# Middle feed-forward networks start on Strassen tiles whose operand forms are built pair by pair in the stage before

### Which function is being tuned?

```python
for layer in range(DEPTH):
    h = h + 0.5 * swiglu(rms_norm(h, norm_ffn1[layer]), ...)
    h = h + mixer(rms_norm(h, norm_mix[layer]))
    h = h + 0.5 * swiglu(rms_norm(h, norm_ffn2[layer]), ...)
return rms_norm(h, norm_final)[:, N_META:]
```

### Which lines change?

f = 1 and 2 have no ordinary tiles any more (`LEADS = (2, 0, 0, 2)`); their weights for j = 0 and 1 are planned as Strassen tiles, and `lead` is not called for them. In the stage before, `block_high` and `block_low` are replaced for them by `pair_high` and `pair_low`, which make all seven forms from a pair of row tiles: B11 and T1 after the even tile, T2, T3, N4, B21 and B22 after the odd one. B12 isn't made. PE waits at j = 0 for each pair k of each form. The squares of these two networks use `up` as their only buffer and `rstd` for the sum, so that `squares` waits for the sum of the tile before; DVE sums a tile's square one tile later. The statistics come after the fourth product of j = 0, the broadcast after the seventh, `spread` at the start of j = 1.

```diff
-LEAD = 2
+LEADS = (2, 0, 0, 2)
@@ sums_of
+        if NORM_FFN.get(NORMS[i]) in EARLY:
+            return up, rstd
@@ GpSimd network
-            first = GU[f][0] + (6 if f in EARLY else 8)
+            first = GU[f][0] + 8
@@ ScalarE squares
-                ahead = 3 if NORMS[i] in NORM_FFN else 1
+                ahead = 3 if NORMS[i] in NORM_FFN and NORM_FFN[NORMS[i]] not in EARLY else 1
@@ ScalarE norm_tile
                 f = NORM_FFN[NORMS[i]]
-                block_high(f, m)
                 if f in EARLY:
+                    pair_high(f, m)
                     squares(i, m, m)
+                else:
+                    block_high(f, m)
...
+        def pair_high(f, m):
+
+            k, odd = divmod(m, 2)
+            g = gain[:, norm_of_ffn(f) * KD + m:norm_of_ffn(f) * KD + m + 1]
+            t2 = xf32[:, FORM_AT["T2"], k, :]
+            if odd:
+                A.activation(xf_hi[:, FORM_AT["B21"]:FORM_AT["B22"] + 1, k, :], two(h[:, m, :]), ACT.Copy, scale=g)\
+                    .then_inc(form_hi, 1)
+                act.wait_ge(form_added, pair_added_at(f, k, "N4"))
+                A.activation(xf_hi[:, FORM_AT["T2"]:FORM_AT["N4"] + 1, k, :],
+                             xf32[:, FORM_AT["T2"]:FORM_AT["N4"] + 1, k, :], ACT.Copy).then_inc(form_hi, 1)
+            else:
+                A.activation(xf_hi[:, FORM_AT["B11"], k, :], h[:, m, 0:TH], ACT.Copy, scale=g).then_inc(form_hi, 1)
+                act.wait_ge(form_added, pair_added_at(f, k, "T1"))
+                A.activation(t2, t2, ACT.Copy, scale=g).then_inc(t1_gained, 1)
+                act.wait_ge(t1_gained, GAINED_BEFORE[f] + k + 1)
+                A.activation(xf_hi[:, FORM_AT["T1"], k, :], t2, ACT.Copy).then_inc(form_hi, 1)
@@ ScalarE ffn
-            lead(f)
+            if f not in EARLY:
+                lead(f)
             for c, n_tiles in enumerate(CHUNKS):
-                for j in range(max(LEAD, CHUNK_AT[c]), CHUNK_AT[c] + n_tiles):
+                for j in range(max(LEADS[f], CHUNK_AT[c]), CHUNK_AT[c] + n_tiles):
...
-                    if not after_down:
+                    if j and not after_down:
                         silu(J - 1)
...
+                    if j == 0:
+                        act.wait_ge(sum_done, 7 * norm_of_ffn(f) + 7)
                     A.activation(up[:, C:W], banks[:, acc, 0:C], ACT.Copy).then_inc(copied, 1)
@@ VectorE
+        def pair_low(f, m):
+
+            i, (k, odd) = norm_of_ffn(f), divmod(m, 2)
+            g = gain[:, i * KD + m:i * KD + m + 1]
+            t1, t2 = FORM_AT["T1"], xf32[:, FORM_AT["T2"], k, :]
+            if f == 1:
+                dve.wait_ge(out_added, m + 1)
+            else:
+                dve.wait_ge(down_added, (f - 1) * KD + m + 1)
+            if odd:
+                dve.wait_ge(t1_gained, GAINED_BEFORE[f] + k + 1)
+                dve.wait_ge(form_ready, pair_form_at(f, k, "T1"))
+                V.scalar_tensor_tensor(t2, h[:, m, TH:T], g, t2, ALU.mult, ALU.subtract).then_inc(form_added, 1)
+                dve.wait_ge(form_added, pair_added_at(f, k, "T2"))
+                for name, tile in (("T3", m - 1), ("N4", m)):
+                    V.scalar_tensor_tensor(xf32[:, FORM_AT[name], k, :], h[:, tile, 0:TH],
+                                           gain[:, i * KD + tile:i * KD + tile + 1], t2,
+                                           ALU.mult, ALU.subtract).then_inc(form_added, 1)
+                dve.wait_ge(form_hi, pair_form_at(f, k, "B22"))
+                at = slice(FORM_AT["B21"], FORM_AT["B22"] + 1)
+                V.scalar_tensor_tensor(xf_lo[:, at, k, :], two(h[:, m, :]), g, as32(xf_hi[:, at, k, :]),
+                                       ALU.mult, ALU.subtract).then_inc(form_ready, 1)
+                dve.wait_ge(form_hi, pair_form_at(f, k, "N4"))
+                at = slice(FORM_AT["T2"], FORM_AT["N4"] + 1)
+                V.tensor_tensor(xf_lo[:, at, k, :], xf32[:, at, k, :], as32(xf_hi[:, at, k, :]),
+                                ALU.subtract).then_inc(form_ready, 1)
+                add_square(i, m - 1)
+            else:
+                V.tensor_tensor(t2, h[:, m, TH:T], h[:, m, 0:TH], ALU.subtract).then_inc(form_added, 1)
+                if m:
+                    add_square(i, m - 1)
+                dve.wait_ge(form_hi, pair_form_at(f, k, "B11"))
+                V.scalar_tensor_tensor(xf_lo[:, FORM_AT["B11"], k, :], h[:, m, 0:TH], g,
+                                       as32(xf_hi[:, FORM_AT["B11"], k, :]), ALU.mult, ALU.subtract)\
+                    .then_inc(form_ready, 1)
+                dve.wait_ge(form_hi, pair_form_at(f, k, "T1"))
+                V.tensor_tensor(xf_lo[:, t1, k, :], t2, as32(xf_hi[:, t1, k, :]), ALU.subtract)\
+                    .then_inc(form_ready, 1)
@@ VectorE ffn, j = 0 and 1
+                    if j == 1:
+                        spread(norm_before)
...
+                    if j == 0:
+                        variance(norm_before)
...
+                    if j == 0:
+                        diagonal(norm_before)
@@ VectorE, end of a network (f == 1) and of the output projection
             add_to_h(f, KD - 1).then_inc(down_added, 1)
-            if f != 2:
+            if f == 0:
                 weights_to(n)
             norm_tile(norm_after, KD - 1)
-            if f != 1:
+            if f == 1:
+                weights_to(n)
+                add_square(norm_after, KD - 1)
+            else:
                 variance(norm_after)
...
-            weights_to(WOUT[m] + 2)
+            if m < KD - 1:
+                weights_to(WOUT[m] + 2)
             norm_tile(norm_of("ffn2_0"), m)
             if m < KD - 1:
                 weights_to(WOUT[m] + 3)
+        weights_to(GU[1][0])
+        add_square(norm_of("ffn2_0"), KD - 1)
@@ TensorE product
                 for k in range(KP):
+                    if j == 0:
+                        pe.wait_ge(form_ready, pair_form_at(f, k, FORM_OF[q]))
@@ TensorE ffn
                     for q in range(7):
                         product(j, q)
+                        if j == 0 and q == 3:
+                            statistics(i)
+                    if j == 0:
+                        broadcast(i)
```

More of the change, by code:

```diff
@@ L970, in lead @@
             n0, n1, J = GU[f][0], GU[f][1], f * FF_TILES
-            early = f in EARLY
             weights_to(n0)
[L973 to L989, removed]
+            late_squares(f, 0, 4)
+            weights_to(n0 + 1)
+            late_squares(f, 4, KD)
+            t1_gain(f)
+            weights_to(n0 + 2)
+            form_high(f, "T1")
+            weights_to(n0 + 3)
+            form_high(f, "T2")
             weights_to(n1)
-            if early:
-                silu(J)
             weights_to(n1 + 1)
[L995 to L998, removed]
+            silu(J)
             weights_to(n1 + 2)
[L1000 to L1004, removed]
+            form_high(f, "T3")
+            act_form_high(J, "B11")
             weights_to(n1 + 3)
             form_high(f, "N4")
-            if not early:
-                act_form_high(J, "T1")
+            act_form_high(J, "T1")
         def end_square(D, step):
@@ L1376, in late_squares @@
         def late_squares(f, n0, n1):
-            if f not in EARLY:
-                for n in range(n0, n1):
-                    add_square(norm_of_ffn(f), n)
+            for n in range(n0, n1):
+                add_square(norm_of_ffn(f), n)
         def variance(i):
@@ L1533, in lead @@
                 n0, n1, J = GU[f][0], GU[f][1], f * FF_TILES
-                early = f in EARLY
                 weights_to(n0)
[L1536 to L1558, removed]
+                late_squares(f, 0, 3)
@@ L1560, in lead @@
+                t1_sum(f)
+                late_squares(f, 3, 6)
+                weights_to(n0 + 1)
+                late_squares(f, 6, KD)
+                weights_to(n0 + 2)
+                variance(norm_before)
+                t2_sum(f)
+                weights_to(n0 + 3)
+                diagonal(norm_before)
+                form_low(f, "T1")
                 weights_to(n1)
-                if early:
-                    plain_gate(0, J)
-                else:
-                    less_t2(f, "N4")
+                less_t2(f, "N4")
@@ L1645, in ending @@
                     end_scale(1, m)
-            lead()
+            early = f in EARLY
+            if not early:
+                lead()
             for c, n_tiles in enumerate(CHUNKS):
-                for j in range(max(LEAD, CHUNK_AT[c]), CHUNK_AT[c] + n_tiles):
+                for j in range(max(LEADS[f], CHUNK_AT[c]), CHUNK_AT[c] + n_tiles):
                     n0, J, t = GU[f][j], f * FF_TILES + j, j - CHUNK_AT[c]
@@ L1656, in ffn @@
                     plain, even, odd = kind_of(j - 1)
-                    if j == LEAD:
+                    if j == 1:
+                        spread(norm_before)
+                    if j and j == LEADS[f]:
                         plain_gate(j - 1, J - 1)
@@ L1666, in ffn @@
```

(24 more changed lines are left out.)

101 lines of the change are left out of this document (43 added, 58 removed).

### What does the profiler show before the change?

The page is one execution under the profiler, slowest core; times in us unless marked ns, Lnnn a source line. Parts: engine busy times, 40 slices in busy tenths (PEclk is TensorE's granted clock), DMA queues, the critical chain, the costliest instruction groups (busy, mean ns, idle before and its releaser), DMA issues.

```text
span 2430.1 us, 37452 instructions
## 1 busy us (share of the span) xinstructions
PE 2384.7 (98%) x13364; PEld 2337.8 (96%) x13364; DVE 1776.0 (73%) x3300; ACT 1272.8 (52%) x2408; POOL 393.6 (16%) x450
## 2 busy tenths in 40 slices
PE   8999999999899999999999999999999999999998
PEld 8999999999579999999999999999999999999997
DVE  7878878653745878778666877877655887887766
ACT  7555555531645555655545565555543565565553
POOL 1111111106001111111101111111102211111110
PEclk9999999999999999999999999999999999999998
DMA  5555555422004455555534555555421455556553
GB/s 155 121 123 123 126 124 122 107 92 73 18 27 96 92 122 128 116 122 122 119 97 88 122 122 122 122 122 122 102 79 40 120 122 122 124 125 128 124 119 116
DMA packets 144760, 265.18 MB, mean 109 GB/s; under 512 B 16448, under 2 KB 29120, under 8 KB 144448
## 3 DMA queue, kind: packets, MB, share of 16 engines
q1 hardware_dynamic: 92160, 167.34, 24.4%
q0 software_dynamic: 52416, 95.44, 23.4%
HBM read 259.44 MB, written 3.28 MB: 108 GB/s over the span
## 4 chain that ended last, share of the span: by engine, by line
PE 92%; DVE 3%; issue 2%; ACT 2%; DMA 0%; POOL 0%; SPq 0%; POOLq 0%; DVEq 0%; ACTq 0%
PE banks L2037 16%; PE banks L2038 16%; PE banks L2036 16%; PE banks L1950 13%; PE banks L2109 7%; PE banks L2110 7%; PE banks L2111 7%; PE banks L2055 5%; PE banks L1943 3%; PE banks L2238 1%; ACT xf_hi L899 1%; PE banks L2216 0%; DVE xf_lo L1311 0%; PE banks L1986 0%; PE banks L2204 0%
## 5 line engine op out<-in xcount | busy, mean ns | idle before, releaser
L2037 PE MATMUL banks<-xf_lo,w_hi 128*128 128x400 f32 (+2 forms) x2240 | 766.9, 342 | 0.0
L2036 PE MATMUL banks<-xf_hi,w_hi 128*128 128x400 f32 (+2 forms) x2240 | 764.6, 341 | 2.0 <-ACT p L1058 1.7
L2038 PE MATMUL banks<-xf_hi,w_lo 128*128 128x400 f32 (+2 forms) x2240 | 765.0, 342 | 0.0
L743 POOL DMA_DIRECT2D w_lo<-gate_up_dram x268 | 232.1, 869 | 1348.3 <-ACT w_lo L855 1341.7
L856 ACT ACTIVATE w_hi<-w_sum 128x512 fp32r<-128x512 f32 x464 | 286.0, 626 | 273.2 <-DVE w_sum L1249 130.9
L2036 PEld LDWEIGHTS banks<-xf_hi,w_hi 128*128 128x128 f32 x2240 | 420.2, 188 | 3.4 <-issue 3.4
L2038 PEld LDWEIGHTS banks<-xf_hi,w_lo 128*128 128x128 f32 x2240 | 422.4, 189 | 0.0
L2037 PEld LDWEIGHTS banks<-xf_lo,w_hi 128*128 128x128 f32 x2240 | 420.4, 188 | 0.0
L855 ACT ACTIVATE w_lo<-raw 128x512 fp32r<-128x512 f32 x364 | 228.3, 627 | 233.5 <-PE banks L2038 113.0
L856 ACT ACTIVATE w_hi<-raw 128x512 fp32r<-128x512 f32 (+2 forms) x492 | 291.3, 597 | 75.2 <-PE banks L1950 72.4
L1265 DVE TENSOR_TENSOR w_lo<-w_sum,w_hi 128x512 fp32r<-128x512 f32 x464 | 320.1, 690 | 9.6 <-ACT w_hi L856 9.6
(11 more groups left out here) (221 smaller groups left out, 3548.8 us busy)
## 6 DMA issues: line engine op xcount, KB each, us to landing
raw<-gate_up_dram SPq DMA_DIRECT2D x352, 256.0 KB, 5.0
w_lo<-gate_up_dram POOLq DMA_DIRECT2D x268, 256.0 KB, 5.9
raw<-down_dram SPq DMA_DIRECT2D x128, 256.0 KB, 4.6
w_lo<-down_dram POOLq DMA_DIRECT2D x96, 256.0 KB, 6.3
raw<-down_rest_dram SPq DMA_DIRECT2D x80, 192.0 KB, 2.4
raw<-w_in_dram SPq DMA_DIRECT2D x20, 256.0 KB, 3.2
raw<-w_fourier_dram SPq DMA_DIRECT2D x8, 576.0 KB, 3.7
raw<-w_out_dram SPq DMA_DIRECT2D x16, 256.0 KB, 3.1
```

The lines of the kernel that those rows point to most:

```text
L743: pool.dma_start(w_lo[:, n % NS, 0:u.cols], source(LOADS[u.of[u.kind]].what), accum_op=ALU.add).then_inc(low_made[n % NS], 16)
L2036: M.matmul(out, a_hi, b_hi, start=fresh and k == 0, stop=False, skip_group_check=True)
L2037: M.matmul(out, a_hi, b_lo, start=False, stop=False, skip_group_check=True)
L2038: ins = M.matmul(out, a_lo, b_hi, start=False, stop=k == KP - 1, skip_group_check=True)
```

### How fast was the old version?

| | us |
|---|---|
| runs, median (lowest, highest) | 2433.49 (2433.34, 2435.55) |
| profiled execution: span from the first to the last instruction | 2430.1 |
| PE busy with matmuls | 2384.7 (98%) |
| DVE busy | 1776.0 (73%) |
| ACT busy | 1272.8 (52%) |
| POOL busy | 393.6 (16%) |

### What happened to the run time?

The kernel needs nearly the same time, 0.31% more.

The changed kernel takes 2439.95 us (median of 12 runs), the kernel before beside it 2431.79 (12 runs): ratio 1.0031, 95% interval 1.0024 to 1.0038, or +7.5 us (+5.8 to +9.2) where +4.5 was forecast. The time lies in the range of 2432.5 to 2441.5; of the three cases it is *slower*, which had 0.38, and not the likeliest. (The prediction starts from an earlier median, 2433.49; single runs of the kernel before go from 2428 to 2436 here.) The profiled execution took 2440.37 us.

What follows compares the result with a forecast made beforehand. PE was taken as the bound, busy 98% of the span. Matmuls saved, two waits and two slow restarts summed as -8.75 + 5.3 + 4.8 + 2 x 1.6 = +4.5 us: from 2433.49 to 2438.0, range 2432.5 to 2441.5.

Steps and rivals of the forecast that it cites:

- slower: Rival: half clock after each network's restart costs 2.4 us instead of 1.6; +6.2 us, 2439.7; chance 0.38.
- The saving: Middle networks: 12 fewer matmuls for each of four tiles, 48 x 0.1823 = 8.75 us, 4.38 a network.
- The work beside the stage before: Forms moved into the stage before, hidden beside its matmuls: costed at nothing until the last m.
- The path to P6: At j = 0, P6 waits for ACT's copy of P1's bank behind square(7): 5.3 us late (f = 1), 4.8 (f = 2).
- E: End of the last matmul of m = 7 in the stage before; the path's times count from it.
- DVE's lag in network 2: DVE's add for m = 7 before f = 2 comes 1.1 us late, with 0 as the other end.
- The clock: After PE's gap ahead of P6, half-rate matmuls lose 1.6 us per network, with 0 and 2.4 as ends.
- The faster rival: ACT's copy of P1's bank isn't behind the square; only forms and S4's lo hold PE: -6.2 us, 2427.2; chance 0.12.
- No change: Rival: gaps don't touch the clock and DVE is free for f = 2: +0.3 us, 2433.8; no separate chance.
- j = 1: Second Strassen tile, where `spread` delays the silu: P3 just in time, zero or up to 0.5 us a network.
- the 0.50 for no visible change: Chance given to a measured time within 0.2% (4.9 us) of the kernel before.
- The case's upper end: Forecast's own case ran from +0.3 to +7.5 through f = 2's lag, the clock and up to 1 us at j = 1.

Runs made afterwards that it cites:

- copy_first: Changed kernel with ScalarE's square of tile 7 moved behind the copies of P1 and P5; 2427.84 us, ratio 0.9987 to the kernel before.
- early_copy: Changed kernel with P1's copy between the last pair's high parts, square of tile 7 after the weights, VectorE's weights and statistics reordered; 2428.22 us, ratio 0.9984.
- sum_early: Changed kernel with VectorE's sum of square 6 moved ahead of the last pair's low parts; 2431.29 us, ratio 1.0001 to the kernel before.

### Why the prediction came out as it did

- **The saving** held in the main: 48 matmuls are gone, and with the waits removed 7.6 us of the 8.75 are seen in the networks.
- **The work beside the stage before** cost nothing, as said: from its first matmul to network 1's first the output projection takes 72.03 us (691.92 to 763.95), before it was 72.00, and the rest of network 1's down projection 52.80 as before.
- **The path to P6** held step by step. With E at 764.11 (0.16 behind P1's start) the forecast was: sum of square 6 done at E + 6.50, next step of ACT at 7.31, copy begun at 8.87, P6 at 9.53. The trace has 6.50, 7.31, 8.87 and 9.45. P6 is 5.24 late (5.3 said) and 4.73 (4.8 said). DVE's lag in network 2, which no row of before showed and I worked out from the order, is 1288.29 - 1287.19 - 0.04 = 1.06 us (1.1 said).
- **The clock was the term mis-sized.** I took 1.6 us per network, from the start of the kernel, because its gap of 3.58 us was the nearest to 5. It cost 2.58 and 2.42, the other end, as at the output projection, and the half clock lasted 5.5 and 5.2 us behind P6's start where 3 to 5 were said. Over these runs nothing is lost behind gaps of 1.5 and 2.0 us, 1.61 behind 2.3 and 2.8 alike, 2.4 to 2.6 behind 4.7 and 5.2. The length of the gap is not all of it: at the output projection 2.43 were lost behind waits of only 0.63 us and, before that, 1.46 us. So the nearest gap was no price for a longer one, and what else sets it isn't shown. With 2.5 in its place the sum is -8.75 + 5.3 + 4.8 + 5.0 = +6.4, the slower rival's case (2.4 a network, +6.2). That the rival's 2439.7 comes so near the measured 2439.95 is in part luck: it starts from 2433.49, 1.70 us above the kernel before as measured beside the change, and the measured +7.5 holds the 1 us that stays open.
- **The Trainium skill's rule** (TensorE: Matmul & The Clock Gate, section "HAM oscillation — how this bites in real kernels": waits between bursts bring the half clock back each time) is borne out by the windows above for the gaps of 2.3 us and more, and not for those of 1.5 and 2.0 us, behind which the clock stays at 1.00. The filled gap shows the other side of it: with matmuls in the wait the clock stays, and 5.1 us come back.
- **The faster rival** fell on the order, as argued: the copy does stand behind the square. With the square behind the copy the networks gain 4.6 us (copy_first, its weights still stand ahead of the copy), and with P6 on time 5.2 (early_copy), where 6.2 was said. **No change** fell by the clock, and by DVE's lag in network 2 (4.73 late, 3.75 said); without the clock the filled gap comes out at +1.5 in the networks, +0.3 said.
- **j = 1**: P3 begins 0.10 us late in network 1 and on time in network 2 (zero, or up to 0.5 us, was said).
- **The chances**: with 2.5 per network the forecast would have been slower by more than 0.2%, and the 0.50 for no visible change too high. The case's upper end is added up wrongly: +0.3, 1.1, 4.8 and 1 make +7.2, not +7.5, and the range's end of 2441.5 (+8.0) lies above either, so it left out nothing there.

### What carries over to other kernels?

When a product is the first to add on to a bank that another engine must copy out, walk that engine's queue up to the copy: what stands ahead of it, and what each of these waits for. An instruction that nobody needs soon (here a square for the statistics) should stand behind every copy that PE waits for, and that holds for the next copy too. Price a new gap of PE as its own length plus a slow restart (ahead of P6 here 1.6 to 2.6 us behind gaps of 2.3 us and more, nothing behind 2.0 and less), and if the gap can't go, matmuls into a spare bank can buy the restart back.

### What was not expected of the hardware?

The releaser that the profile names can be the wrong one: for P6 of the changed kernel it gives "issue" in network 1 and "DVE w_lo" in network 2, a low part that had ended 0.79 us before, where ACT's copy had ended only 0.10 us before. And a shorter wait is not just proportionally cheaper: from sum_early to copy_first P6 starts 0.77 and 0.76 us sooner, but the networks are 2.30 and 1.98 us shorter, since the clock falls behind the one gap and stays at 1.00 behind the other.
